# A fused encoder step on eight cores: window scores placed beside the two maps' scores, part-array products regrouped

**Profile.** How to read it: one execution, slowest core, us unless ns; L and a number is a source line. 1 busy time by engine, 2 the same in 40 slices (tenths; PEclk the granted TensorE clock), 3 DMA queues, 4 the chain that set the end, 5 groups by cost and what they waited for, 6 DMA issues and landing times.

```text
span 218.8 us, 3879 instructions; the slowest of 8 cores (216.9 to 218.8 us)
## 1 busy us (share of the span) xinstructions
PE 212.5 (97%) x1571; PEld 197.2 (90%) x1571; DVE 110.1 (50%) x221; ACT 82.5 (38%) x169; POOL 55.6 (25%) x45
## 2 busy tenths in 40 slices
PE   7799999999999999999999999999999999999994
PEld 2589998999989998969899879997999989999993
DVE  1278996596285050456320149945412933138383
ACT  4279978504070124436240037212221532326051
POOL 2223910759044006708404005400000000030000
PEclk9999999999999999999999999999999999999999
DMA  5999988775597300111503074333693069995002
GB/s 103 223 343 291 341 208 295 235 267 155 173 333 183 139 0 0 25 74 29 192 0 96 3 207 177 94 115 109 186 326 132 36 212 305 289 292 222 0 25 82
DMA packets 15010, 35.66 MB, mean 163 GB/s; under 512 B 2816, under 2 KB 7168, under 8 KB 14864
## 3 DMA queue, kind: packets, MB, share of 16 engines
q1 hardware_dynamic: 14848, 35.40, 52.0%
q10 hardware_dynamic: 144, 0.01, 0.1%
HBM read 34.08 MB, written 1.44 MB: 162 GB/s over the span
## 4 chain that ended last, share of the span: by engine, by line
PE 94%; DMA 3%; DVE 1%; ACT 0%; SPq 0%; issue 0%
PE wide L538 16%; PE wide L539 15%; PE wide L540 15%; PE bank L564 7%; PE wide L816 7%; PE wide L564 7%; PE wide L839 4%; PE wide L629 4%; PE bank L652 3%; DMA x_first<-xT 3%; PE wide L828 3%; PE bank L608 2%; PE wide L789 2%; PE bank L641 2%; PE wide L664 1%; PE bank L683 1%
## 5 line engine op out<-in xcount | busy, mean ns | idle before, releaser
L538 PE MATMUL wide<-x_hi,w_hi 128*128 128x384 f32 (+1 forms) x208 | 68.7, 330 | 2.1 <-DVE x_lo L1290 1.3
L539 PE MATMUL wide<-x_lo,w_hi 128*128 128x384 f32 (+1 forms) x208 | 66.2, 318 | 0.0
L540 PE MATMUL wide<-x_hi,w_lo 128*128 128x384 f32 (+1 forms) x208 | 66.1, 318 | 0.0
L538 PEld LDWEIGHTS wide<-x_hi,w_hi 128*128 128x128 f32 x208 | 39.1, 188 | 5.5 <-ACT x_hi L976 3.4
L539 PEld LDWEIGHTS wide<-x_lo,w_hi 128*128 128x128 f32 x208 | 39.2, 188 | 0.0
L540 PEld LDWEIGHTS wide<-x_hi,w_lo 128*128 128x128 f32 x208 | 39.1, 188 | 0.0
L1223 POOL TENSOR_TENSOR w_lo<-w_raw,w_hi 128x1024 fp32r<-128x1024 f32 x8 | 19.3, 2415 | 33.6 <-ACT w_hi L968 33.4
L564 PEld LDWEIGHTS bank<-x_gained,w_raw 128*128 128x128 f32 x128 | 16.3, 190 | 1.8 <-issue 1.5
L564 PE MATMUL bank<-x_gained,w_raw 128*128 128x144 f32 x128 | 17.3, 288 | 0.0
L564 PE MATMUL wide<-x_gained,w_raw 128*128 128x144 f32 x128 | 16.4, 287 | 0.0
L564 PEld LDWEIGHTS wide<-x_gained,w_raw 128*128 128x128 f32 x128 | 16.0, 190 | 0.1
(11 more groups left out here) (218 smaller groups left out, 321.3 us busy)
## 6 DMA issues: line engine op xcount, KB each, us to landing
w_raw<-w_in SPq DMA_DIRECT2D x24, 512.0 KB, 5.6
w_raw<-w_out SPq DMA_DIRECT2D x6, 512.0 KB, 8.9
w_raw<-w_gate SPq DMA_DIRECT2D x6, 512.0 KB, 9.0
w_raw<-kb_cache SPq DMA_DIRECT2D x4, 512.0 KB, 5.6
w_raw<-vb_cache SPq DMA_DIRECT2D x4, 512.0 KB, 5.9
x_first<-xT SPq DMA_DIRECT2D x2, 520.0 KB, 9.3
x_middle<-xT SPq DMA_DIRECT2D x2, 520.0 KB, 11.5
early<-xT SPq DMA_DIRECT2D x2, 520.0 KB, 13.2
```

What stands on the lines that cost most here:

```text
L538: pe.matmul(out, hi, x_hi[:, k, columns], start=start, stop=False)
L539: pe.matmul(out, hi, x_lo[:, k, columns], start=False, stop=False)
L540: return pe.matmul(out, lo, x_hi[:, k, columns], start=False, stop=stop)
```

**Old kernel.**

- time, median of 3 runs: 221.3 us (221.18 to 221.62)
- span of the profiled execution, slowest core: 218.8 us
- the other cores' spans: 216.9 to 218.2 us
- TensorE busy: 212.5 us (97%)
- VectorE / ScalarE / GpSimd busy: 110.1 / 82.5 / 55.6 us
- mean granted clock of TensorE: 1.000
- TensorE's waits on others, all that are listed: 1.3, 1.0, 0.5 and 0.2 us
- HBM traffic over the span: 162 GB/s

**Computes.**

```python
qa, ka, va, za, qb, kb, vb, zb = split_in(rms_norm(xp, pre_norm_g[l]), w_in[l])
oa = window_attn_prompt(qa, ka, va, a_sinks[l])      # 8 heads, window of 256 keys, softmax with a sink
ob = diff_out(diff_attn_prompt(qb, kb, vb, lam), b_subln_g[l], l)   # 4 heads, two softmax maps each, all 1024 keys
mix = merge(oa, za, ob, zb, w_out[l])                # concat(oa*silu(za), ob*silu(zb)) @ w_out
xp = finish(xp, mix, p_prompt[l], post_norm_g[l], w_gate[l], w_ple[l], ple_norm_g[l])
# the same for the sample of each core, with cached keys and values
# window attention:
#   s = q k^T * HEAD_DIM^-0.5 + bias;  p = exp(s - m) / (sum + exp(sink - m));  o = p v
# differential attention, per head:
#   p0, p1 = softmax of two maps (64 of the head's 128 query and key rows each);  o = (p0 - lam * p1) v
```

**Modification.** Window scores no longer have places of their own: those of set t stand in the third bank of the places of scores(t), for t of 0 and 1, and VectorE's bias passes over them follow the bias pass of the map in the same place. scores_a(0) follows scores(0), scores_a(1) follows scores(1), average_a(1) goes from inside k2 to just before the sample's scores, turn_a(1) from k2 into k3, and average_caches comes right after scores(3). The sample's tile of v0 is turned together with va. pick_sample and turn_normed_sample get operands padded with zeros to 128 rows and columns. The third sum of squares is written in the third bank of qb's place. ScalarE's and VectorE's lists and the order of the loads follow. The core of the diff:

```diff
@@ -66,7 +66,7 @@
 SPLIT = {"k0": 0, "v0": 1, "ka": 2, "va": 3, "k1": 4, "v1": 5, "k2": 6, "k3": 7, "v2": 8, "v3": 9}
 BLOCKS = (["k0", "v0"] + [f"qb{h}" for h in range(BH)] + ["ka", "va"] + [f"qa{g}" for g in range(AG)]
           + ["k1", "v1", "za0", "za1", "k2", "k3", "za2", "v2"] + [f"kc{i}" for i in range(4)]
-          + ["v3", "za3", "zb0", "zb1"] + [f"vc{i}" for i in range(4)] + ["zb2", "zb3"]
+          + ["v3", "za3", "zb0"] + [f"vc{i}" for i in range(4)] + ["zb1", "zb2", "zb3"]
           + [f"out{j}" for j in (0, 2, 4, 6, 1, 3, 5, 7)] + [f"gate{j}" for j in (0, 2, 4, 1, 3, 5, 6, 7)])
 EXTRA = ("out5", "out7", "gate0", "gate2")
 RING = [b for b in BLOCKS if b not in EXTRA]
@@ -78,22 +78,24 @@
 W_IN = [b for b in BLOCKS if b[0] in "kvqz" and b[:2] not in ("kc", "vc")]
-WIDE = [("k0", 0, 1, 2), ("v0", 1, 1, 2), ("qb", 0, 0, 2), ("kva", 1, 1, 2), ("qa", 0, 0, 2),
-        ("s00", 1, 1, 1), ("s01", 0, 1, 1), ("k1", 1, 1, 2), ("a0", 0, 1, AG), ("v1", 1, 1, 2), ("a1", 0, 1, AG),
-        ("s10", 1, 1, 1), ("s11", 0, 1, 1), ("k2", 1, 1, 2), ("k3", 0, 1, 2), ("smp", 1, 1, 2), ("s20", 0, 1, 1),
+WIDE = [("k0", 0, 1, 2), ("v0", 1, 1, 2), ("qb", 0, 1, 2), ("kva", 1, 1, 2), ("qa", 0, 0, 2),
+        ("s00", 1, 2, 1 + AG // 2), ("s01", 0, 2, 1 + AG // 2), ("k1", 1, 1, 2), ("v1", 0, 1, 2),
+        ("s10", 1, 2, 1 + AG // 2), ("s11", 0, 2, 1 + AG // 2), ("k2", 1, 1, 2), ("k3", 0, 1, 2), ("smp", 1, 1, 2), ("s20", 0, 1, 1),
         ("s21", 1, 1, 1), ("v2", 0, 1, 2), ("s30", 1, 1, 1), ("s31", 0, 1, 1), ("v3", 1, 1, 2)]
 PAIRS = [("sub", 2, 1, 1), ("mix0", 0, 0, 2), ("mix1", 1, 0, 2), ("mix2", 2, 0, 2), ("mix3", 3, 0, 2), ("own", 4, 1, 1), ("subs", 5, 1, 0),
          ("ple0", 4, 1, 2), ("ple1", 5, 1, 2), ("ple2", 0, 1, 2), ("ple3", 1, 1, 2),
          ("gate0", 2, 0, 0), ("gate1", 3, 0, 0), ("gate2", 4, 0, 0), ("gate3", 5, 0, 0), ("gate4", 0, 0, 0)]
 BANKS = [(name, i % 2, 0 if name[0] == "z" else 1, taken) for i, (name, taken) in enumerate(
-    [("r0", 0), ("r1", 0), ("r2", 0), ("v0a", 1), ("v0b", 1), ("za0", 1), ("v0s", 1), ("va", 2), ("za1", 1),
+    [("r0", 0), ("r1", 0), ("v0a", 1), ("v0b", 1), ("za0", 1), ("va", 3), ("za1", 1),
      ("t0a", 1), ("t0b", 1), ("o0", 1), ("ta0a", 1), ("ta0b", 1), ("za2", 1), ("oa0", 1),
-     ("v1a", 1), ("v1b", 1), ("v1s", 1), ("ta1a", 1), ("ta1b", 1), ("oa1", 1),
-     ("t1a", 1), ("t1b", 1), ("o1", 1), ("za3", 1), ("tsa", 1), ("tsb", 1), ("tsc", 1), ("t2a", 1), ("t2b", 1),
-     ("zb0", 1), ("zb1", 1), ("os", 2), ("zb2", 1), ("post", 2), ("v2a", 1), ("v2b", 1), ("v2s", 1), ("zb3", 1),
+     ("v1a", 1), ("v1b", 1), ("v1s", 1), ("t1a", 1), ("t1b", 1), ("ta1a", 1), ("ta1b", 1), ("oa1", 1),
+     ("o1", 1), ("za3", 1), ("tsa", 1), ("tsb", 1), ("tsc", 1), ("t2a", 1), ("t2b", 1),
+     ("zb0", 1), ("os", 2), ("zb1", 1), ("zb2", 1), ("post", 2), ("v2a", 1), ("v2b", 1), ("v2s", 1), ("zb3", 1),
      ("o2", 1), ("t3a", 1), ("t3b", 1), ("v3s", 1), ("v3a", 1), ("v3b", 1), ("picked", 1), ("o3", 0),
      ("last", 0), ("mixsum", 0), ("plesum", 0)])]
+
+SUMS = ("r0", "r1", "qb")
 def wait(eng, sem, value):
@@ -139,10 +141,10 @@
         p, _, gone, _ = self.unit[unit]
         wait(pe, self.gone[p], gone)
-    def ready(self, eng, unit):
+    def ready(self, eng, unit, part=1):
         p, made, _, _ = self.unit[unit]
-        eng.wait_ge(self.made[p], made + 1)
+        eng.wait_ge(self.made[p], made + part)
     def out(self, eng, unit, short=0):
...
@@ -584,14 +595,13 @@
             def spread(unit, columns):
-                bank.free(pe, unit)
-                if unit == "r2":
-                    pe.wait_ge(norms.by_dve, 1)
+                place = wide if unit == "qb" else bank
+                place.free(pe, unit)
                 size = columns.stop - columns.start
                 for part in range(2):
-                    last = pe.matmul(bank.at(unit)[:, 0:size], ones_r[:], total_parts[:, part, columns], start=(part == 0),
+                    last = pe.matmul(sums_at(unit)[:, 0:size], ones_r[:], total_parts[:, part, columns], start=(part == 0),
                                      stop=(part == 1))
-                last.then_inc(bank.full(unit), 1)
+                last.then_inc(place.full(unit), 1)
             def turn_v(n):
@@ -613,8 +623,8 @@
                 pe.wait_ge(zeroed, 5)
                 bank.free(pe, "va")
                 for j in range(3):
-                    last = pe.transpose(bank.at("va")[:, j * P:(j + 1) * P], vaT[:, j * P:(j + 1) * P], ident)
-                last.then_inc(bank.full("va"), 1)
+                    pe.transpose(bank.at("va")[:, j * P:(j + 1) * P], vaT[:, j * P:(j + 1) * P], ident)
+                pe.transpose(bank.at("va")[:, 3 * P:4 * P], vT[:, SAMPLE.start:SAMPLE.start + P], ident).then_inc(bank.full("va"), 1)
             def scores(n):
@@ -655,15 +665,14 @@
             def scores_a(t):
-                unit = f"a{t}"
                 wide.out(pe, "kva")
                 wide.out(pe, "qa")
-                wide.free(pe, unit)
                 for j in range(2):
                     for m in range(2):
-                        last = pe.matmul(wide.at(unit)[:, m, j * BAND:(j + 1) * BAND],
+                        last = pe.matmul(wide.at(f"s{t}{m}")[:, 2, j * BAND:(j + 1) * BAND],
                                          qa[rows_of(m), 2 * t + j, 0:P], kaT[rows_of(m), 0:BAND], start=True, stop=True)
-                last.then_inc(wide.full(unit), 1)
+                        if j == 1:
+                            last.then_inc(wide.full(f"s{t}{m}"), 1)
             def turn_a(t):
                 pe.wait_ge(scaled_a, t + 1)
@@ -755,8 +764,9 @@
             def pick_sample():
                 pair.out(pe, "own")
+                pe.wait_ge(pick_clear, 1)
                 bank.free(pe, "picked")
-                pe.matmul(bank.at("picked")[0:BH * DSEQ, 0:P], pick_sb[:], o_b[:], start=True, stop=True).then_inc(bank.full("picked"), 1)
+                pe.matmul(bank.at("picked")[:, 0:P], pick_sb[:], o_b[:], start=True, stop=True).then_inc(bank.full("picked"), 1)
             def turn_normed():
@@ -769,9 +779,9 @@
             def turn_normed_sample():
                 pe.wait_ge(normed_ready, 2)
+                pe.wait_ge(normed_clear, 1)
                 pair.free(pe, "subs")
-                pe.transpose(pair.at("subs")[:, 0:BH * DSEQ], normed[0:BH * DSEQ, BH, :],
-                             ident[0:BH * DSEQ, 0:BH * DSEQ]).then_inc(pair.full("subs"), 1)
+                pe.transpose(pair.at("subs")[:, 0:P], normed[:, BH, :], ident).then_inc(pair.full("subs"), 1)
             def turn_normed_last():
@@ -882,8 +892,8 @@
             def spread_all():
                 pe.wait_ge(total_low, 1)
                 pe.wait_ge(total_high, 2)
-                for n, (first, size) in enumerate(CHUNKS):
-                    spread(f"r{n}", slice(first, first + size))
+                for unit, (first, size) in zip(SUMS, CHUNKS):
+                    spread(unit, slice(first, first + size))
             pe.wait_ge(x_g_done, KT)
             own_blocks("qb", "qb", [(1, spread_all)])
@@ -897,20 +907,20 @@
             gate_block("za0")
             scores(0)
-            turn_own(0)
+            scores_a(0)
             turn_va()
             gate_block("za1")
             head_block("k1", {5: [lambda: turn(0)]})
             average(0)
-            scores_a(0)
-            head_block("v1", {3: [lambda: scores_a(1)], 6: [lambda: turn_a(0)]})
+            head_block("v1", {3: [lambda: turn_a(0)]})
             gate_block("za2")
             scores(1)
+            scores_a(1)
             average_a(0)
             turn_v(1)
-            head_block("k2", {2: [lambda: turn_own(1)], 4: [lambda: turn_a(1)],
-                              6: [lambda: average_a(1)], 7: [lambda: turn(1)]})
-            head_block("k3", {})
+            head_block("k2", {2: [lambda: turn_own(1)], 7: [lambda: turn(1)]})
+            head_block("k3", {2: [lambda: turn_a(1)]})
+            average_a(1)
             scores_sample()
             average(1)
             scores(2)
@@ -919,8 +929,8 @@
                               6: [lambda: turn(2)]})
             gate_block("zb0")
             scores(3)
+            average_caches()
             gate_block("zb1")
-            average_caches()
             gate_block("zb2")
             head_block("v3", {2: [lambda: turn_sample_window()], 3: [lambda: turn_v(2)], 5: [lambda: turn_own(2), lambda: gate_block("zb3")],
                               6: [lambda: average(2)], 7: [lambda: turn(3)]})
@@ -999,14 +1009,12 @@
             def copy_v(n):
                 copy_v_tiles(n)
                 bank.ready(act, f"v{n}s")
-                if n == 0:
-                    act.wait_ge(zeroed, 5)
                 act.activation(own_b[0:DSEQ, n * P:(n + 1) * P], bank.at(f"v{n}s")[0:DSEQ, 0:P],
                                ACT.Copy).then_inc(bank.taken(f"v{n}s"), 1)
             def exponent(n):
                 for m in range(2):
```

(96 more changed lines are left out.)

**Forecast.** TensorE, busy 97% of the span, was taken to bound the kernel. 221.3 - 0.9 (savings) + 2.6 (wait) + 0.2 (zb1's weights) = 223.2, stated as 223.0 us since small savings might be larger; range 222.0 to 224.2.

**Effect.** New time over old: 1.011, so slower.

| | before | after |
|---|---|---|
| time, median | 221.24 us (220.96 to 221.62) | 223.91 us |
| ratio to the kernel before | | 1.011 (95% interval 1.0078 to 1.0143) |
| span of the profiled execution, slowest core | 218.8 us | 221.8 us |
| spans of the other cores | 216.9 to 218.2 us | 218.3 to 221.6 us |
| mean granted clock of TensorE, lowest core | 0.999 | 0.992, on five of eight cores |

The change makes the kernel slower by 1.1%, 2.4 us by the ratio; the medians of the table lie 2.7 us apart. Executions in which two or more cores had a mean granted clock under 0.93, or that took over 1.5% longer than the fastest of their kernel, are left out of all ratios and counts, such as one of 227.4 us that the table's median of four still holds.

What follows compares the result with a forecast made beforehand.

Steps and rivals of the forecast that it cites:

- Size of the wait: At the second bank of v1's transposes, TensorE waits 2.8 us for ScalarE's copy, where it lost 0.2 before.
- zb1's weights: Before gate_block zb1, weights loading behind the store of v2 land about when wanted; 0.2 us allowed as a loss.
- The savings: Fewer changes between part-array and full-array products, some 0.7 us, and a 0.2 us wait lost at the third sum; 0.9 us.
- the third sum of squares: At the third sum, a wait of 0.2 us on VectorE goes away.
- the regrouped products: About six sets of products lose their changes between part-array and full-array products, some 0.7 us in all.
- the six sets of the forecast: Two window scores, second window average, cache average, pick, sample's transpose: each loses two changes, 0.1 to 0.2 us a set.

**Why the forecast was right in its direction and size, and where its terms were not.**

**The main cause.** The kernel became 1.1% slower (2.4 us by the ratio, 2.7 us by the medians) because ScalarE takes the first window average out of PSUM only after the two exponentials of head 1, while TensorE needs that bank for the transposes of v1. TensorE waits 2.4 us for it on every core. With that one line moved back the changed kernel took 0.9988 of the kernel before instead of 1.011. With this copy and the one after it moved behind the exponentials in the kernel before, and nothing else changed, it took 1.016; the second of these copies, that of v1's transposes, stood behind the exponentials in the kernel of 0.9988 as well. The forecast had this wait and the way to it: both small banks needed, the copy behind the exponentials, the second exponential behind VectorE's second bias pass, the copy the releaser.

**Size of the wait.** 2.8 us were forecast, of which 0.2 us had been lost before; 2.42 were measured, 2.5 us more on each core than with the copy moved back. The sum had VectorE's passes, the exponential and the copy end to end with rounding up at each joint; the trace has the copy end 0.2 us sooner and TensorE arrive 0.2 us later.

**The clock.** The forecast had the wait cost its own length and nothing more. It missed that an idle TensorE can lose clock: the granted clock was 0.55 over the 3.6 us behind the wait on the slowest core, and two thirds of the cores (16 of 24) showed such a fall. In the traced execution it made each of the five cores that had it 1.5 us later than the three that did not. With the wait filled by 20 small products all eight traced cores were as fast in this stretch as those three, but the kernel's time fell by only 0.2%, inside the intervals. So what the fall adds to the time of the kernel stays open, between nothing and about 1.4 us by the intervals.

**zb1's weights.** The forecast saw that these weights, of the gate block that follows the caches' average, now load behind the store of v2, and allowed 0.2 us because they would land about when they are wanted. With this load issued ahead of the store, on top of the copy moved back, the kernel went from 0.9988 to 0.9902: 1.9 us. This is the term most off on the side of the losses. The first load behind the store is wanted 4.4 us after its issue, where the kernel before left 6.4 us. The single wait in the trace differs from core to core, 0 to 1.3 us in the changed kernel and 0 to 2.1 us with the copy ahead; the slowest core sets the time, so the worst one counts and not the middle one. On the core that waited 2.1 us the clock fell as well, and wait and fall together made it 4.0 us later than a core without either.

**The savings.** 0.9 us were forecast for the third sum of squares and the regrouped products. With both costs removed the kernel took 0.9902 of the kernel before: 2.2 us were saved. The traces agree. On core 0, from the first product of the sums of squares to the first product of the mix's sums, the kernel before needs 195.10 - 36.11 = 158.99 us, and the changed one with the copy ahead 192.66 - 35.91 = 156.75 us, 2.24 less, with no wait listed on that core in either stretch but 0.2 us before. The third sum is 0.45 us of it (1.50 us before, 1.05 after, for the three sums), not 0.2. The rest is some 1.8 us. Spread over the six sets of the forecast it is 0.3 us a set, where 0.1 to 0.2 were put; of these sets only the pick was taken apart. What was overlooked is seen around the pick: products on either side of a part-array product start later too. First the kernel before, then the kernel with both costs removed, TensorE's timeline:

```profile
178.09 1.25 PE L816 MATMUL wide<-z,w_raw 128*128 128x144 f32 x8
179.26 0.43 PE L759 MATMUL bank<-o_b,pick_sb 128*64 128x128 f32 x2
179.63 1.25 PE L816 MATMUL wide<-z,w_raw 128*128 128x144 f32 x8
180.71 1.50 PE L652 MATMUL bank<-v_tok,turned 128*128 128x128 f32 x12
```

```profile
176.38 1.25 PE L826 MATMUL wide<-z,w_raw 128*128 128x144 f32 x8
177.47 0.38 PE L769 MATMUL bank<-o_b,pick_sb 128*128 128x128 f32 x2
177.69 1.15 PE L826 MATMUL wide<-z,w_raw 128*128 128x144 f32 x8
178.67 1.50 PE L662 MATMUL bank<-v_tok,turned 128*128 128x128 f32 x12
```

From the first group's start to the last one's it is 2.62 us before and 2.29 after. Only 0.15 of these 0.33 us lie in the pick (0.37 and 0.22); the rest lies in the group ahead (1.17 and 1.09) and the group behind (1.08 and 0.98). The Trainium skill (TensorEngine Tiling (Array Packing), Key Properties) says that a change of tiling mode drains TensorE. The pick, whose output takes 64 columns before and 128 after, fits this, at 0.33 us for the way in and out; the draining itself is not seen in a run here.

**The sum.** By ratios it now reads: savings -1.0%, zb1's weights +0.9%, the copy +1.2%, together +1.1%, or 221.2 - 2.2 + 1.9 + 2.7 = 223.6. That these add up to the measured ratio is no test of them, as each is the step from one of four kernels to the next. Nor are they what one core loses: on most cores of the changed kernel the copy costs 2.5 us of wait and 1.5 of clock, and the step of 2.7 us is smaller because the slowest core of the kernel with the copy moved back lost more at zb1's weights. The forecast of 223.0 us was near because savings and zb1's weights were both too small by much the same amount, 1.3 and 1.7 us. That they cancel is luck. The forecast rested on the right wait, but not on a right balance of the rest.

**What to carry to other kernels.**

When an engine's list is reordered, walk each rotating buffer: for every unit that is to be written, find the engine that empties the unit before it, and what now stands ahead of that emptying in its list. A short copy out of PSUM belongs ahead of long work that waits for another engine; here one line was worth 1.2%. Where loads share one queue, ask also what wait a load now stands behind, since a store that waits for a result holds back every load after it, and size such a term by the worst core.

**What the runs showed of the hardware that was not expected.**

- A wait of 2.4 us in an otherwise full TensorE was followed by a stretch of 3.6 us at a granted clock of 0.55 on the slowest core. Such a fall struck 16 of 24 cores in three executions of one program, not all: core 3 of the profiled execution had the same 2.4 us and a mean clock of 1.000. A fall made a core 1.5 us later. Why it strikes one core and not another stays open.
- Going to a part-array product and back cost 0.33 us around a set of two products, more than half of it in the full-array products next to them.
- The wait for the first weight block issued behind the store of v2 was 0 to 2.1 us over the eight cores of one execution, with 4.4 us between issue and use on each of them; with 6.4 us, in the kernel before, no core waited. Why the block lands later on some cores, where its first product came up to 6.7 us after its issue, no run here tests.
